# Where weight slices are converted and small reductions done: six reorderings in a two-block transformer kernel

## What was changed

Six places are touched. The per-token root of the second block's first norm (r_tok) is turned onto the partitions by two small matmuls and a copy, where VectorE did two multiply-and-reduce operations. The four sums of squares of retention go to one PSUM bank, where they took turns on two. At projection 20 VectorE converts the slice first and pumps as at all other projections. At the start of the first feed-forward, at the first values of the second block, and around the second out-projection, the conversions stand at other places of ScalarE's and VectorE's programs. No conversion is added or removed.

```diff
--- before.py
+++ after.py
@@ -191,7 +191,7 @@
 
         s_m1, s_m3, s_m3d = sem("s_m1"), sem("s_m3"), sem("s_m3d")
         s_mt, s_an, s_hd = sem("s_mt"), sem("s_an"), sem("s_hd")
-        s_rtc, s_u = sem("s_rtc"), sem("s_u")
+        s_rt, s_rtc, s_u = sem("s_rt"), sem("s_rtc"), sem("s_u")
 
         s_cv, s_ca, s_cb, s_gl, s_gv = (sem(f"s_{n}") for n in ("cv", "ca", "cb", "gl", "gv"))
         s_zh, s_zl, s_down = sem("s_zh"), sem("s_zl"), sem("s_down")
@@ -231,7 +231,6 @@
         SB_E = lambda h: work[:, 2 * (h % 4) + 1, 0:418]
         SB_CK = ((0, 0, 258), (114, 258, 402), (242, 402, 418))
         B_S2, B_T2, B_O2 = (3, 4), 5, (6, 7)
-        RET_SUM = lambda h: bank[B_S2[0] if h % 2 else B_T2][:, 0:S]
         VR_BANK = ((0, 1), (2, 5))
         W_OUT_BANK = lambda m: m if m < 7 else 4
 
@@ -611,6 +610,11 @@
                     e.wait_ge(s_pp, 4)
                     e.wait_ge(s_sq, 11 + 3)
                     mm(bank[2][:, 0:S], ones, qk[:, 8, 0:S], True, False).then_inc(s_sum, 1)
+                elif n == 6:
+                    e.wait_ge(s_rs, 5)
+                    for b in range(2):
+                        t = mm(bank[2][:, S + b:S + b + 1], rb[0:1, 0, b * 128:b * 128 + 128], ones[0:1, 0:1], False, True)
+                    t.then_inc(s_rt, 1)
 
             e.wait_ge(s_an, 8 + 2)
             values(B_V2, (3, 4), (0, 128), N_IN2, vh=a2h, vl=a2l)
@@ -686,11 +690,9 @@
 
             def ret_sum(h):
                 e.wait_ge(s_rqa, h + 1)
-                if h % 2:
-                    e.wait_ge(s_rp, 3)
-                if h >= 2:
-                    e.wait_ge(s_rln, h - 1)
-                mm(RET_SUM(h), ones, qk[:, 8 + 2 * h, 0:S], True, True).then_inc(s_rss, 1)
+                if h:
+                    e.wait_ge(s_rln, h)
+                mm(bank[B_T2][:, 0:S], ones, qk[:, 8 + 2 * h, 0:S], True, True).then_inc(s_rss, 1)
 
             def pump2(p):
                 for h in range(8):
@@ -714,7 +716,7 @@
 
             def proj2(t, i, p):
                 if t == 2:
-                    e.wait_ge(s_ln, 5)
+                    e.wait_ge(s_rtc, 1)
                 elif t >= 3:
                     e.wait_ge(*ev2(t - 3))
                 tile(i, bank[t % 3][:, 0:S], A2[0], A2[1], range(KT), mid=lambda: pump2(p)).then_inc(s_blk, 1)
@@ -1022,8 +1024,8 @@
                 for k in range(KT):
                     if k == 3 and n == 0:
                         hi_to(B_FF + 4)
-                    elif k in (4, 6) and n == 1:
-                        hi_to(B_V2 + (4 if k == 4 else 5))
+                    elif k == 4 and n == 1:
+                        hi_to(B_V2 + 4)
                     e.wait_ge(s_hd, 8 * n + k + 1)
                     weighed_hi(k, dst[:, k, 0:n1 - n0], hT[:, k, n0:n1], gcol)
                     e.activation(qk[:, 8 + k, 0:n1 - n0], hT[:, k, n0:n1], ACT.Square).then_inc(s_sqa, 1)
@@ -1046,7 +1048,7 @@
                     for half in range(2):
                         i = up1(j, half)
                         if j:
-                            hi_to({(2, 0): B_FF + 10, (3, 0): B_FF + 12}.get((j, half), i + 4))
+                            hi_to(i + 4)
                         c = COL_CONV + 4 * (half * FF1 + j)
                         slot = (2 * j + half) % 6
                         e.wait_ge(s_u, 2 * j + half + 1)
@@ -1058,8 +1060,6 @@
                             e.preload_act_table_set(GELU_SET)
                         if half == 0 and j:
                             z_hi(j, (j - 1) % 4, tmpb[:, (2 * j - 1) % 6, 0:S], s_gv, down1(j - 5) if j >= 5 else None)
-                        if (j, half) == (1, 0):
-                            hi_to(B_FF + 9)
                     e.wait_ge(s_cb, 2 * j + 1)
                     g = tmpb[:, 2 * j % 6, 0:S]
                     e.activation(g, g, ACT.Gelu_apprx_tanh).then_inc(s_gl, 1)
@@ -1080,7 +1080,6 @@
             root(3, bank[0][:, 0:S], S, 1024)
             hi_to(B_V2 + 3)
             residual_hi(1, NM, L, COL_GMIX, a2h)
-            hi_to(B_V2 + 6)
             ple_out(2)
             ple_out(3)
             hi_to(B_V2 + 9)
@@ -1142,7 +1141,7 @@
                 e.wait_ge(s_rss, h + 1)
                 if h >= 2:
                     e.wait_ge(s_rn, 2 * h - 2)
-                e.activation(r, RET_SUM(h), ACT.Ln, bias=eps, scale=1.0 / 256).then_inc(s_rln, 1)
+                e.activation(r, bank[B_T2][:, 0:S], ACT.Ln, bias=eps, scale=1.0 / 256).then_inc(s_rln, 1)
                 e.wait_ge(s_rln, h + 1)
                 e.activation(r, r, ACT.Exp, scale=-0.5).then_inc(s_rrs, 1)
 
@@ -1219,14 +1218,15 @@
 
             e.preload_act_table_set(EXP_SET)
             hi_to(B_WOUT2 + 5)
-            for m in range(8):
+            for m in range(9):
+                if 3 <= m < 8:
+                    hi_to(B_WOUT2 + m + 4)
                 if m:
-                    hi_to(B_WOUT2 + max(m + 4, 6))
-                e.wait_ge(s_x2, m + 1)
-                weighed_hi(m, a1h[:, m, 0:S], xk(m), COL_GMLP)
-                if m >= 5:
-                    e.wait_ge(s_sqp, Q_UP2 + m - 4)
-                e.activation(qk[:, 2 if m == 0 else 3 + m % 4, 0:S], xk(m), ACT.Square).then_inc(s_sqa, 1)
+                    e.wait_ge(s_x2, m)
+                    weighed_hi(m - 1, a1h[:, m - 1, 0:S], xk(m - 1), COL_GMLP)
+                    if m - 1 >= 5:
+                        e.wait_ge(s_sqp, Q_UP2 + m - 5)
+                    e.activation(qk[:, 2 if m == 1 else 3 + (m - 1) % 4, 0:S], xk(m - 1), ACT.Square).then_inc(s_sqa, 1)
 
             hi_to(B_FF2 + 4)
             root(5, bank[7][:, 0:S], S, 1024)
@@ -1511,8 +1511,6 @@
             for m in range(8):
                 if m >= 3:
                     lo_to(B_WOUT + m + 4)
-                if m == 7:
-                    lo_to(B_FF + 3)
                 e.wait_ge(s_sqa, 4 + m + 1)
                 e.tensor_copy(qk[:, m, 0:LQ], bank[MIX_BANK[m]][:, 0:LQ]).then_inc(s_mt, 1)
 
@@ -1548,6 +1546,7 @@
                     if n > 1:
                         e.wait_ge(s_sq, done)
 
+            lo_to(B_FF + 3)
             add_normed(0, lambda k: qk[:, k, 0:LQ], COL_G1, rb[:, 1, 0:LQ], 2, T0, L, N_UP1, COL_G2, a1h, a1l, {6: B_FF + 4})
             e.wait_ge(s_sqa, 12 + 8)
             square_tree(12, 4, LQ, 4)
@@ -1566,7 +1565,7 @@
                 if n >= 8:
                     e.wait_ge(s_cb, n - 7)
                 e.tensor_tensor(work[:, n % 8, 0:LQ], bank[n % 4][:, 0:LQ], rb[:, 0, 0:LQ], ALU.mult).then_inc(s_u, 1)
-                lo_to({1: B_FF + 6, 3: B_FF + 8, 4: B_FF + 9, 5: B_FF + 10, 6: B_FF + 11, 7: B_FF + 12}.get(n, i + 4))
+                lo_to(B_FF + 6 if n == 1 else i + 4)
 
             up_out(0)
             for j in range(FF1 + LAG1):
@@ -1617,13 +1616,9 @@
             e.wait_ge(s_sqa, 28 + 8)
             square_tree(8, 8, S, 11)
             lo_to(B_V2 + 9)
-            e.wait_ge(s_cst, 16)
-            e.wait_ge(s_rs, 5)
-            for b in range(2):
-
-                e.tensor_tensor_reduce(tmpb[:, b, 0:128], rb[:, 0, b * 128:b * 128 + 128], ident, 1.0, 0.0, ALU.mult, ALU.add,
-                                       r_tok[:, b:b + 1]).then_inc(s_rtc, 1)
-            e.wait_ge(s_rtc, 2)
+            e.wait_ge(s_rt, 1)
+            e.tensor_copy(r_tok, bank[2][:, S:S + 2]).then_inc(s_rtc, 1)
+            e.wait_ge(s_rtc, 1)
             values2_out(B_V2, lambda c: va[:, c, :], (3, 4), s_va, r_tok)
             lo_to(B_V2 + 11)
             values2_out(B_V2 + 4, lambda c: va[:, 2 + c, :], (6, 7), s_va, r_tok)
@@ -1772,12 +1767,8 @@
                         silu_lo(m)
 
             def proj2(t, i, p):
-
-                if t != 20:
-                    lo_to(i + 4)
+                lo_to(i + 4)
                 pump2(p)
-                if t == 20:
-                    pump2(p + 1)
                 o = bank[t % 3][:, 0:S]
                 e.wait_ge(s_blk, i + 1)
                 r = rb[:, 0, 0:S]
@@ -1788,10 +1779,7 @@
                 else:
                     to = qk[:, 8 + t // 2, 0:S] if t < 16 else QR(t - 16) if t < 20 else gr[:, t - 28, :] if t < 36 else GATE2(t - 36)
                     e.tensor_tensor(to, o, r, ALU.mult).then_inc(s_evD, 1)
-                if t == 20:
-                    lo_to(i + 4)
-                else:
-                    pump2(p + 1)
+                pump2(p + 1)
 
             for t in range(24):
                 proj2(t, B_QK2 + t, 2 * t)
@@ -1813,20 +1801,15 @@
                 mix(N_MIX2, m, S, bank[(2 * m) % 8][:, 0:S], bank[(2 * m + 1) % 8][:, 0:S], GATE2(m), GATE2(8 + m))
             mix_lo(N_MIX2, 7, a2h, a2l)
 
-            def mix_out(m):
-                e.wait_ge(s_blk, B_WOUT2 + m + 1)
-                e.tensor_tensor(xk(m), xk(m), bank[W_OUT_BANK(m)][:, 0:S], ALU.add).then_inc(s_x2, 1)
-
-            lo_to(B_WOUT2 + 4)
-            for m in range(3):
-                mix_out(m)
             lo_to(B_WOUT2 + 5)
-            for m in range(8):
-                if m >= 3:
-                    mix_out(m)
+            for m in range(9):
```

(8 more changed lines are left out.)

## What the kernel has to compute

```python
# first block
xn = rms_norm(h, g0); proj = xn @ w_in            # forgetting + stick-breaking attention
mixed = (sigmoid(g_a) * (o_a @ w_o_fox) + sigmoid(g_b) * (o_b @ w_o_sb)) @ w_out
h = h + rms_norm(mixed, g1); xn = rms_norm(h, g2)
u = causal_depthwise_conv(xn @ w_up, conv_w, conv_b)
u_gate, u_val = split(u); ffn = (gelu(u_gate) * u_val) @ w_down
h = h + rms_norm(ffn, g3)
# second block
proj = rms_norm(x, g_mix) @ w_in_2                # qa ka va | qr kr vr gr | gates
ya = rms_norm(diff_attention(qa, ka, va, lam), g_diff)   # 8 heads
yr = silu(gr) * rms_norm(retention(qr, kr, vr), g_ret)   # 4 heads
x = x + (sigmoid(gate_a) * (ya @ w_bd) + sigmoid(gate_r) * (yr @ w_br)) @ w_out_2
x = x + square(relu(rms_norm(x, g_mlp) @ w_ff1)) @ w_ff2
x = x + sigmoid(rms_norm(x, g_ple) @ w_gate) * (p @ w_ple)
return rms_norm(x, g_final)
```

## Where the time went without the edit

| | |
|---|---|
| measured, median of 3 | 925.47 us (925.32 to 925.92) |
| profiled execution | 925.32 us, span 924.1 us |
| PE (matmul) busy | 909.8 us, 98% of the span |
| PEld (weight load) busy | 874.7 us, 95% |
| DVE (VectorE) busy | 669.4 us, 72% |
| ACT (ScalarE) busy | 478.8 us, 52% |
| POOL (GpSimd) busy | 58.2 us, 6% |
| the chain that ended last | PE 88%, DVE 7%, ACT 2%, issue 1%, DMA 1% |
| DMA | 154.72 MB, mean 167 GB/s |

### One profiled run, no edit

How to read it: one execution, slowest core, us unless ns; L and a number is a source line. 1 busy time by engine, 2 the same in 40 slices (tenths; PEclk the granted TensorE clock), 3 DMA queues, 4 the chain that set the end, 5 groups by cost and what they waited for, 6 DMA issues and landing times.

```text
span 924.1 us, 17825 instructions
## 1 busy us (share of the span) xinstructions
PE 909.8 (98%) x7220; PEld 874.7 (95%) x7220; DVE 669.4 (72%) x1172; ACT 478.8 (52%) x850; POOL 58.2 (6%) x124
## 2 busy tenths in 40 slices
PE   8999999999999999999999999999999999999997
PEld 6899998999999999998999979999999999999997
DVE  6654576578888778789799876786658666656676
ACT  5355354646754554467366553554336544444466
POOL 4012100012000000000000000000102000000001
PEclk9999999999999999999999999999999999999999
DMA  7543433655465565564644354566655666665641
GB/s 282 182 139 114 145 126 108 181 162 183 135 192 179 180 197 178 176 199 157 212 138 137 97 188 151 160 183 183 183 160 183 196 191 184 183 183 182 184 158 47
DMA packets 43169, 154.72 MB, mean 167 GB/s; under 512 B 4688, under 2 KB 6224, under 8 KB 42960
## 3 DMA queue, kind: packets, MB, share of 16 engines
q1 hardware_dynamic: 43088, 153.59, 53.9%
HBM read 152.52 MB, written 1.05 MB: 166 GB/s over the span
## 4 chain that ended last, share of the span: by engine, by line
PE 88%; DVE 7%; ACT 2%; issue 1%; DMA 1%; SPq 0%; DVEq 0%; ACTq 0%
PE bank L255 88%; DVE wl L1295 2%; DMA raw<-in_wts 1%; ACT work L1106 1%; ACT wh L846 1%; DVE work L1672 0%; DVE work L1653 0%; DVE tmpb L1876 0%; DVE hT L1878 0%; DVE work L1670 0%; ACT qk L1258 0%; DVE wh L1291 0%; DVE tmpb L1684 0%; PE bank L429 0%; DVE qk L1691 0%
## 5 line engine op out<-in xcount | busy, mean ns | idle before, releaser
L1295 DVE TENSOR_TENSOR wl<-raw,wh 128x1024 fp32r<-128x1024 f32 x285 | 352.5, 1245 | 120.6 <-ACT wh L846 118.9
L846 ACT ACTIVATE wh<-raw 128x1024 fp32r<-128x1024 f32 x250 | 261.1, 1052 | 150.5 <-PE bank L255 144.5
L255 PE MATMUL bank<-a2h,wh 128*128 128x256 f32 x896 | 255.2, 286 | 0.0
L255 PE MATMUL bank<-a2h,wl 128*128 128x256 f32 x896 | 251.7, 282 | 0.0
L255 PE MATMUL bank<-a2l,wh 128*128 128x256 f32 x896 | 249.6, 282 | 0.0
L255 PE MATMUL bank<-a1h,wh 128*128 128x258 f32 (+1 forms) x800 | 226.2, 284 | 0.6 <-issue 0.6
L255 PE MATMUL bank<-a1h,wl 128*128 128x258 f32 (+1 forms) x800 | 224.5, 282 | 0.0
L255 PE MATMUL bank<-a1l,wh 128*128 128x258 f32 (+1 forms) x800 | 220.0, 282 | 0.0
L255 PEld LDWEIGHTS bank<-a2h,wh 128*128 128x128 f32 x896 | 168.8, 188 | 3.0 <-issue 2.7
L255 PEld LDWEIGHTS bank<-a2h,wl 128*128 128x128 f32 x896 | 168.8, 188 | 0.0
L255 PEld LDWEIGHTS bank<-a2l,wh 128*128 128x128 f32 x896 | 167.8, 188 | 0.3
(11 more groups left out here) (233 smaller groups left out, 994.4 us busy)
## 6 DMA issues: line engine op xcount, KB each, us to landing
raw<-in_wts SPq DMA_DIRECT2D x285, 512.0 KB, 3.7
csb<-in_cst SPq DMA_DIRECT2D x1, 1428.0 KB, 10.8
hT<-in_xT SPq DMA_DIRECT2D x2, 544.0 KB, 4.4
out<-va SPq DMA_DIRECT2D x2, 512.0 KB, 2.9
va<-in_pT SPq DMA_DIRECT2D x1, 256.0 KB, 3.7
gr<-in_lamv SPq DMA_DIRECT2D x1, 128.0 KB, 10.6
ccol<-in_fcst SPq DMA_DIRECT2D x1, 126.0 KB, 4.8
```

The costliest lines, as they stand in the source:

```text
L255: return e.matmul(o, lhsT, rhs, start=start, stop=stop, skip_group_check=True)
L846: e.activation(wh[:, i % NHL, :], raw[:, i % NRAW, :], ACT.Copy).then_inc(s_hi, 1)
L1295: e.tensor_tensor(lo, src, hi.bitcast(F32), ALU.subtract).then_inc(s_lo, 1)
```

## A guess before measuring

The prediction took the kernel to be bound by TensorE, busy 98% of the span. Its terms, 1.7 + 0.2 + 1.8 - 0.6 + 1.9 + 0.9 = 5.9 us, gave 931.2 us, range 928.6 to 933.6.

## Timing with the edit

Change in run time: +0.7%.

The changed kernel takes 931.67 us (median of 4, 931.63 to 931.85), the kernel before 925.39 us in the same comparison: ratio 1.007, interval 1.0058 to 1.0084 (5.4 to 7.8 us), so 6.3 us longer.

The account below looks back on a forecast made before the run.

Parts of the forecast that it names:

- Bound: Whole kernel: TensorE is busy 98% of the span, so a part counts where it makes TensorE's sequencer wait.
- Fifth slice of the second block's values, +1.7: Second block's values: low half, ready at 434.7 and asked for at 434.91, would be ready at 436.6, +1.7 us.
- First feed-forward, +1.5 and +0.4: Its start: ninth-and-later slices lose a step of lookahead, +1.5 us; conversion of 1.9 us moved ahead of the residual, +0.4.
- Second out-projection, +0.9: Its sixth slice, ready at 696.0 before, would be ready at 698.6 but wanted at 697.65, +0.9 us.
- Retention, +1.8: Four sums share a bank: second and fourth wait for the first's logarithm, about 0.9 us twice, +1.8 us.
- Projection 20, -0.6: Transposes of the last differential head wait 1.1 us more, a wait of 1.63 us goes away, -0.6 us.
- The rival, that the earlier order cost 2 us: Projection 20: the earlier order was what cost, gain 2 us; part of the way to 923.5, given little chance.
- The small matmuls, +0.2: Second block's per-token root: two new one-row matmuls add about 0.2 us; the reductions they replace were off the path.
- Slack hidden by the profile: Late slices: all absorbed by slack that the modelled ends of matmuls hide; part of the 923.5 us case, given little.
- The strongest way to the other side: Whole kernel: projection 20 gains 2 us, late slices are absorbed, sums overlap queued work; about 923.5 us, given little.
- the term of the root: Second block's per-token root: the two new one-row matmuls add about 0.2 us.

## Review

### Why the prediction was right, and which of its terms was not

The main cause of the 6.3 us is late weight slices: the conversions of a few slices (weights split into a rounded part by ScalarE's copy and a rest by VectorE's subtraction) end after TensorE asks for them. With the late conversions alone the kernel took 929.94 us against 924.99, 4.9 us more by the ratio. The rest is retention's sums on one bank (1.8 us more alone) and the per-token root by small matmuls (1.0 more alone), less 0.8 for the ordinary order at projection 20, whose interval just reaches no difference. The four parts sum to 6.9 us, inside the interval of the whole (5.4 to 7.8 us). The steps below are differences of the start of the same matmul in two traces.

- **Bound.** It was said that only what makes TensorE wait counts. Right: the matmul starts of both kernels run in parallel except at a few steps, 6.6 us in sum, every one of which lies at a place that the change touches or, with 0.2 us, behind one. Two shifts do not: 0.2 us in the first 25 us, and 0.65 us in one stretch of the profiled execution.
- **Fifth slice of the second block's values, +1.7.** Right, with 1.60: the slice was ready 0.2 us ahead of need in the kernel before, and its conversion now stands behind two copies of 1.06 us together. With the late conversions at this place and at the out-projection alone the kernel took 927.57 us against 925.02.
- **First feed-forward, +1.5 and +0.4.** Right in size, with 1.72 and 0.35; the timed share, by difference of the kernel with all late conversions and the one without those of this stage, is 2.3 us. The slices were partly misnamed: the stage's eighth came late (1.50) and the ninth a little (0.22), not "the ninth and later". TensorE asked for the eighth at 249.09 in the kernel before, 0.2 us later than the prediction read. The copy started after the gelu, at 248.30, and TensorE waited 1.21 us for the subtraction behind it.
- **Second out-projection, +0.9.** Right, with 0.90, and another 0.21 at its end that had not been forecast.
- **Retention, +1.8.** Right in size, with 0.89 and 0.83; with the four sums on one bank alone the kernel took 926.75 us against 924.99. The waits are for the logarithm of the sum just before, so the fourth sum waits for the third's logarithm, where the prediction spoke of the first's.
- **Projection 20, -0.6.** It was said that the last head's transposes wait 1.1 us more and a wait of 1.63 us at a later sum goes away. Right in sign and in mechanism: the transposes lost 1.02 us and the sum won 1.91, and with the ordinary order alone the kernel took 924.23 us against 924.99. The forecast was 0.3 us short of the traced 0.9. The rival, that the earlier order cost 2 us, had the sign right and more than twice the size.
- **The small matmuls, +0.2.** This is the step that failed: a term mis-sized. The term had no working. The root by matmuls costs 0.71 to 0.74 us at its place and 0.2 at a later transposition, 1.0 us when timed alone (0.2 to 1.9 inside the interval). Each of the two matmuls is two records, each with a load of 128 weight columns, and the loads run one behind the other: four loads took 0.52 us, and with both matmuls done a second time the step at the place grew by 0.47 us. The 0.2 behind it is a pause of VectorE that only the three kernels with this part of the change have, and whose cause is open. The Trainium skill, "TensorE: Matmul & The Clock Gate", LDWEIGHTS (loading the stationary operand), puts a load at columns / 1.2 ns, whatever the number of rows. The trace agrees: 0.11 us for a load with one row, where 128 columns by the rule give 107 ns.
- **Slack hidden by the profile.** The strongest way to the other side was that late slices would be absorbed by slack that the trace does not show. Nothing was: the forecast waits of 1.9, 1.7 and 0.9 us came out at 2.07, 1.60 and 0.90, and the late conversions alone cost 4.9 us.

The total was 5.9 us in the forecast and 6.3 in the measurement. That it came so near is in part luck: the term of the root was too small by 0.5 us at its place and by 0.8 when timed alone, the other losses were off by 0.1 to 0.2 us either way, and the gain at projection 20, larger by 0.3 than forecast, made up for a part.

### What to carry to other kernels

When one engine is busy all the time, shares of busy time don't price a reordering: write down, for each moved piece, when its result is ready and when the full engine's program asks for it, and what the first is later than the second is the cost; it was here, to 0.2 us, at all three places. A PSUM bank that is read by another engine between two writes makes the writer wait for the reader (here 0.8 to 0.9 us longer, 1.25 instead of 0.44 from write to write) if the two writes stand side by side in its program, and a second bank takes it away; and a tiny fp32 matmul costs about its weight loads (0.11 us each here, two to a matmul), however few its columns.

### What the runs showed that was not expected

- The order that favours the piece TensorE will need first (the softmax of the last head, ahead of a slice) was the slower one: it saved 1.0 us at the transposes and cost 1.9 us at a sum of squares 8 us later, since VectorE came to that sum's operand through everything that had been put off.
- In one execution of the changed kernel matmuls of the same shape ran at 120.0 ns instead of 118.7 for some 55 us, at a granted clock of 1.00 in both, and then at the pace of the kernel before again (118.2 in both from 640 to 690 us). It isn't in the traces of the kernels with single parts that could be read, and its cause stays open.
- VectorE pauses 0.26 to 0.28 us before one small instruction in all three kernels with the root by matmuls, some 50 us behind that place, and 0.04 us before the same instruction in the others. Ten microseconds on it delays TensorE by 0.2 us. An edit can cost time far from where it stands.
